# Order of scores, values and transposes inside an attention step of a two-layer transformer kernel

## The chip, the cores and the metric

The kernel is one program on one core of a Trainium2 chip. The metric is the device time of one execution in microseconds (us), median of three runs. TensorE (PE in the profile) does the matmuls and transposes, VectorE is DVE, ScalarE is ACT, GpSimd is POOL, SyncE is SP.

## The reference

Two layers run over 512 tokens of width 1024. The first is a mixer: a differential attention of four heads (two softmaxes per head, the second subtracted), and a sparse attention of eight heads with a compressed, a selected and a window branch; the second has a short convolution, a top-k attention of eight heads with shared keys and values, gates and a feed-forward part. The part that the change touches is this, for every attention, with 128-token query blocks under a causal mask:

```python
s = jnp.einsum('bhcqd,bhckd->bhcqk', qb, k) * scale - slopes * dist   # scores
s = jnp.where(dist >= 0, s, -jnp.inf)
p = jax.nn.softmax(s, axis=-1)
o = jnp.einsum('bhqk,bhkd->bhqd', p, v)                               # values
...
h = rms_norm(x, g); proj = h @ w_in; x = x + (mixed @ w_out)          # projections
```

Head width is 64 for queries and keys. Everything is float32; the projections are split in a high and a low part, so that each takes three matmuls (high times high, high times low, low times high).

## The kernel before

The kernel is a plan: a Python list of events is made first, then every engine's instruction stream is written by walking the same list, so each engine has its events in the same order, and semaphores tie the engines together. `project` emits slots. A slot is one call of `matmuls` (L1657): 6 matmuls of 128x128x512 in the two attentions of the first layer, 12 in that of the second. Before its matmuls a slot can emit one attention step (`attend`, through the function `before`), and after them `tick` lets due follow-up work go: pieces of the next weights' split, evacuations.

The attentions are lists of jobs. A job is one head of the differential attention with its two halves, or a pair of heads of the others, and some query blocks; `STEPS` makes blocks (0, 1), then (2,), then (3,). There are 12 jobs "diff", 28 jobs "nsa" (of which numbers 0, 7, 14 and 21 are the compressed branch and need no scores here) and 12 jobs "dsa". Step k does on TensorE, with `LAG` = 3:

- `score(job k)`, L1693: matmuls with 64 rows of contraction, the two halves c = 0, 1 on either half of the array's rows, in banks 4 and 5. It waits (`lg_done`) until DVE has read the scores of step k - 1.
- `values(job k - 4)`, L1737 in diff (128x128), L1760 in nsa and dsa (128x64: the two heads write either half of the output's partitions), L1752 for compressed jobs (also 128x64). It waits (`pt_done`) for ACT's copies of the transposes of step k - 1, made in buffers `PT`.
- `transpose(job k - 3)`, L1720 or L1713: 128x128. It waits for DVE's scaled probabilities (`p_done`, `scale_done`).

DVE's part of step k is the logits of job k (L1383, L1385: bank to buffer `L`, a ring of `LRING` = 7), which waits for the scores and, per half, for the transposes that free the ring's place; then the coefficients of job k - 1 (L1405 to L1415). ACT's part is the copies of job k - 3's transposes to `PT` (L1120) and then the exponentials of job k (L1127). In the projections beside an attention DVE also makes the low parts of the weights (L1539), and ACT the high parts (L1019).

The diff attention has 17 steps over 16 slots. nsa has 32 steps: 26 over 24 slots (steps 0 and 1 share a slot, and so do 13 and 14), and steps 26 to 31 in a tail without projections, where `heads_out` (L1888, four transposes) stands between steps. dsa has 16 steps, one in each of 16 slots.

Of the kernel before, what the change touches and what calls it, by code (L numbers as in the profile page):

```python
# [117 lines left out]
def build(nc, a, out):  # L118
# [83 lines left out]
    def tick():  # L202
        slot_now[0] += 1
        due = [p for p in pending if p[0] <= slot_now[0]]
        for p in due:
            pending.remove(p)
        for _, do in due:
            do()
# [424 lines left out]
    with ctx:  # L633
# [125 lines left out]
        def columns(job, i):  # L759
            return slice(job.offset(i), job.offset(i) + P * (i + 1))  # L760
# [57 lines left out]
        def wait_free(engine, waits):  # L818
            for name, value in waits:
                engine.wait_ge(by_name[name], value)  # L820
# [26 lines left out]
        def operands(job, c, i):  # L847

            rows = slice(DH * c, DH * c + DH)
            toks = slice(P * i, P * i + P)  # L850
            n = P * (i + 1)
            if job.which == "diff":
                return dq[rows, job.g, toks], dk[rows, job.g, 0:n]
            if job.which == "nsa":
                return nq[rows, job.g, toks], kd[rows, 2 * job.br + (job.g // 2 != c), 0:n]
            return q2[rows, job.g, toks], k2[rows, 0:n]
# [773 lines left out]
        def _(pe):  # L1630
# [48 lines left out]
            def score(job):  # L1679

                for c in range(2):
                    r = job.r + c
                    if r >= 2:
                        pe.wait_ge(lg_done, r - 1)
                if job.which == "diff" and job.first:
                    pe.wait_ge(norm_done, max(u.tiles[job.g % 2].normed for u in (dq_u[job.g // 2], dk_u[job.g // 2])))
                if job.which == "nsa" and job.first:
                    pe.wait_ge(kd_done, 2)
                    pe.wait_ge(norm_done, max(nk_u.tiles[1].normed, nq_u[job.g // 2].tiles[job.g % 2].normed))
                for i in job.blocks:  # L1690
                    for c in range(2):
                        q, k = operands(job, c, i)
                        ins = mm(bank[S_BANKS[c]][:, columns(job, i)], q, k, start=True, stop=True)  # L1693
                        if i == job.blocks[-1]:
                            ins.then_inc(s_done, 1)

            def transpose(job, enter):

                if enter is not None:
                    wait_free(pe, enter)  # L1700
                for c in range(job.nt):
                    t = job.t + c
                    if enter is not None and job.which != "diff":
                        pe.wait_ge(pt_done, job.t)
                    elif t >= job.nt:
                        pe.wait_ge(pt_done, t - job.nt + 1)
                    dst = bank[T_BANKS[c]]
                    if job.compressed:
                        h = 2 * job.g + c
                        pe.wait_ge(cmp_p_done, h // GROUP + 1)  # L1710
                        for j in range(NT):
                            o = P * (h % GROUP) + 32 * j
                            ins = nc.tensor.transpose(dst[0:NCMP, P * j:P * j + P], pc[:, h // GROUP, o:o + NCMP], ident)  # L1713
                    else:
                        if job.which == "diff":
                            pe.wait_ge(p_done, job.n + 1)
                        else:
                            pe.wait_ge(scale_done, 2 * job.pair + c + 1)
                        for o in range(0, job.width, P):
                            ins = nc.tensor.transpose(dst[:, o:o + P], L[:, (job.r + c) % LRING, o:o + P], ident)  # L1720
                    ins.then_inc(tr_done, 1)
# [42 lines left out]
            def attend(which, k, enter):  # L1764

                js = jobs[which]
                if which == "dsa" and k == 0:
                    pe.wait_ge(ix_relu, 3 * DSA_HEADS)
                    pe.wait_ge(sc_evac, q_u[1].tiles[-1].sc)
                    pe.wait_ge(ve_evac, kik_u.tiles[0].ve)  # L1770
                    pe.wait_ge(aux_copied, kik_u.tiles[1].copied)
                if which == "diff" and k == 0:
                    wait_free(pe, diff_enter)
                if k < len(js) and not js[k].compressed:
                    score(js[k])
                if 0 <= k - LAG - 1 < len(js):
                    values(js[k - LAG - 1], enter)
                if 0 <= k - LAG < len(js):
                    transpose(js[k - LAG], enter if k == LAG else None)

            def hidden(t, half):

                kv = t.idx
                if half == 0:
                    wait_free(pe, t.waits)
                    pe.wait_ge(flat_done, 2 * kv + 2)
                pe.wait_ge(w1_in[2 * kv + half], 32 if kv == 0 and half == 0 else 16)
                for q in range(NPAIR // 2):
                    for j in range(2):
                        ins = mm(bank[6][DH * j:DH * j + 2 * NCMP, 0:P], flat[:, kv, 8 * half + q, :],  # L1790
                                 cmp_w1[kv][half][:, q, P * j:P * j + P], start=half == 0 and q == 0,
                                 stop=half == 1 and q == NPAIR // 2 - 1, skip_group_check=True)
                if half == 1:
                    ins.then_inc(hid_mm, 1)
# [49 lines left out]
            for kind, e in plan:  # L1844
# [4 lines left out]
                if kind == "attend":  # L1849
                    attend(e["which"], e["k"], e["enter"])  # L1850
# [109 lines left out]
```

## Time and profile before

| | |
|---|---|
| median of 3 runs | 1083.24 us (1083.12 to 1084.18) |
| profiled execution, its own time | 1083.07 us |
| its span | 1081.3 us |
| TensorE busy | 1061.4 us, 98% |
| granted TensorE clock | 1.00 in all stretches listed below |

The profiled execution's time is 1.8 us over its span, and 0.2 us under the median. In the profile PE is the matmul side of TensorE. A matmul's recorded duration overlaps the next one's; what a matmul costs in a stream is the distance from its start to the next start. A busy PE therefore doesn't mean that nothing can be saved, and idle time is given only where it exceeds the overlap.

### The profile page before, as it was taken

How to read it: one execution, taken by the hardware profiler on the slowest of the kernel's cores; microseconds unless marked ns; L12 is line 12 of the kernel's file. 1: busy time of each engine (PE TensorE's matmuls, PEld its weight loads, DVE VectorE, ACT ScalarE, POOL GpSimd, SP SyncE). 2: the span in 40 equal slices, each digit the busy share in tenths (PEclk: the TensorE clock that was granted, in tenths of full speed). 3: DMA queues.
4: the chain of work that ended last, by engine and by line, in shares of the span. 5: the costliest groups of instructions: out<-in, count | busy, mean ns of one | idle time of the engine just before them, and what ended most of it. 6: DMA issues, size and time to landing. Idle time of an engine off the chain costs nothing.

```text
span 1081.3 us, 14192 instructions
## 1 busy us (share of the span) xinstructions
PE 1061.4 (98%) x5412; PEld 836.0 (77%) x5412; DVE 491.0 (45%) x1037; ACT 444.5 (41%) x781; POOL 409.1 (38%) x307
## 2 busy tenths in 40 slices
PE   8999999999999999999999999999999999999997
PEld 6777776766668877788767888888888888888886
DVE  4754688766661414898588146140000000032434
ACT  6333547676663423423365333351222122232532
POOL 3544530000226343454200145435453535365772
PEclk9999999999999999999999999999999999999999
DMA  9532221111104232223312132322323232322231
GB/s 293 180 96 78 79 72 46 40 40 40 40 2 156 70 117 78 78 78 96 100 40 79 49 108 78 117 76 80 116 78 116 78 116 78 116 78 98 80 115 78
DMA packets 83667, 96.09 MB, mean 89 GB/s; under 512 B 8089, under 2 KB 68722, under 8 KB 83610
## 3 DMA queue, kind: packets, MB, share of 16 engines
q1 hardware_dynamic: 83050, 93.20, 27.4%
q0 software_dynamic: 560, 2.12, 0.6%
q8 instruction: 37, 0.61, 0.2%
q14 instruction: 20, 0.16, 0.0%
HBM read 93.20 MB, written 2.12 MB: 88 GB/s over the span
## 4 chain that ended last, share of the span: by engine, by line
PE 94%; DVE 3%; issue 1%; ACT 1%; DMA 0%; DVEq 0%; SPq 0%; ACTq 0%
PE bank L1657 57%; PE bank L1929 22%; PE bank L1693 4%; PE bank L1720 3%; PE bank L1760 3%; PE bank L1672 1%; PE bank L1737 1%; PE bank L1910 1%; PE bank L1790 1%; PE bank L1865 1%; DVE L L1385 1%; DVE L L1383 0%; DVE zs L1517 0%; PE bank L1752 0%; PE bank L1713 0%
## 5 line engine op out<-in xcount | busy, mean ns | idle before, releaser
L954 POOL TENSOR_TENSOR w_lo<-raw,w_hi 128x512 fp32r<-128x512 f32 (+1 forms) x190 | 267.2, 1436 | 459.2 <-ACT w_hi L1019 446.6
L1657 PE MATMUL bank<-h_hi,w_hi 128*128 128x512 f32 (+1 forms) x584 | 236.5, 405 | 1.6 <-DVE h_lo L1581 1.6
L1657 PE MATMUL bank<-h_hi,w_lo 128*128 128x512 f32 (+1 forms) x584 | 228.2, 391 | 0.0
L1657 PE MATMUL bank<-h_lo,w_hi 128*128 128x512 f32 (+1 forms) x584 | 227.7, 390 | 0.0
L1019 ACT ACTIVATE w_hi<-raw 128x512 fp32r<-128x512 f32 (+3 forms) x94 | 112.4, 1221 | 123.8 <-PE bank L1657 120.7
L997 POOL TENSOR_TENSOR w_lo<-raw,w_hi 128x512 fp32r<-128x512 f32 x88 | 110.7, 1290 | 133.9 <-ACT w_hi L1221 67.0
L1929 PE MATMUL bank<-h_hi,w_hi 128*128 128x512 f32 x352 | 137.0, 389 | 0.9 <-DVE h_lo L1581 0.9
L1929 PE MATMUL bank<-h_lo,w_hi 128*128 128x512 f32 x352 | 137.0, 389 | 0.0
L1929 PE MATMUL bank<-h_hi,w_lo 128*128 128x512 f32 x352 | 137.0, 389 | 0.0
L1657 PEld LDWEIGHTS bank<-h_hi,w_hi 128*128 128x128 f32 (+1 forms) x584 | 109.3, 187 | 32.4 <-issue 7.4
L1657 PE MATMUL bank<-w_hi,h_hi 128*128 128x512 f32 x336 | 131.2, 391 | 0.0
L1657 PE MATMUL bank<-w_lo,h_hi 128*128 128x512 f32 x336 | 130.7, 389 | 0.0
L1657 PE MATMUL bank<-w_hi,h_lo 128*128 128x512 f32 x336 | 130.7, 389 | 0.0
L1657 PEld LDWEIGHTS bank<-h_hi,w_lo 128*128 128x128 f32 (+1 forms) x584 | 109.2, 187 | 24.1
L1657 PEld LDWEIGHTS bank<-h_lo,w_hi 128*128 128x128 f32 (+1 forms) x584 | 109.5, 187 | 21.9 <-issue 1.0
L1619 DVE TENSOR_TENSOR pool<-bank,L 128x512 f32 (+1 forms) x22 | 15.2, 692 | 216.0 <-PE bank L1929 216.0
L1929 PEld LDWEIGHTS bank<-h_hi,w_hi 128*128 128x128 f32 x352 | 66.1, 188 | 14.8 <-issue 1.1
L1929 PEld LDWEIGHTS bank<-h_hi,w_lo 128*128 128x128 f32 x352 | 66.1, 188 | 13.8
L1929 PEld LDWEIGHTS bank<-h_lo,w_hi 128*128 128x128 f32 x352 | 66.1, 188 | 13.7
L1127 ACT ACTIVATE L<-L,st 128x128 f32<-128x128 f32 (+3 forms) x128 | 70.4, 555 | 10.1 <-DVE st L1385 9.9
L1657 PEld LDWEIGHTS bank<-w_hi,h_hi 128*128 128x128 f32 x336 | 63.1, 188 | 13.5 <-issue 0.4
L1657 PEld LDWEIGHTS bank<-w_hi,h_lo 128*128 128x128 f32 x336 | 63.1, 188 | 13.3 <-issue 0.2
(185 smaller groups left out, 1232.3 us busy)
## 6 DMA issues: line engine op xcount, KB each, us to landing
raw<-in_w_in SPq DMA_DIRECT2D x30, 1024.0 KB, 5.3
raw<-in_w_ffn_gate SPq DMA_DIRECT2D x11, 1024.0 KB, 5.3
raw<-in_w_ffn_up SPq DMA_DIRECT2D x11, 1024.0 KB, 5.3
raw<-in_w_out SPq DMA_DIRECT2D x8, 1024.0 KB, 5.0
raw<-in_w_ffn_down SPq DMA_DIRECT2D x8, 1024.0 KB, 5.0
pool<-in_cmp_w SPq DMA_DIRECT2D x4, 1024.0 KB, 9.0
raw<-in_w_in SPq DMA_DIRECT2D x6, 512.0 KB, 5.3
raw<-in_w_ffn_down SPq DMA_DIRECT2D x4, 768.0 KB, 4.4
```

The costliest lines, as they stand in the source:

```text
L954: nc.gpsimd.tensor_tensor(w_lo[:, u.n % 2, cols], raw[:, u.n % 2, cols], w_hi[:, u.n % 2, cols].bitcast(F32), ALU.subtract).then_inc(lo_do ...
L997: nc.gpsimd.tensor_tensor(w_lo[:, n % 2, cols], raw[:, n % 2, cols], w_hi[:, n % 2, cols].bitcast(F32), ALU.subtract).then_inc(lo_done, 1)
L1019: act_fn(w_hi[:, u.n % 2, cols], raw[:, u.n % 2, cols], ACT.Copy).then_inc(hi_done, 1)
L1127: ins = act_fn(x, x, ACT.Exp, scale=-1.0, bias=stat(ST_MN, job, c, i), accum_out=stat(ST_SM, job, c, i))
L1385: ins = v.tensor_tensor_reduce(out=x, in0=src, in1=bias, scale=factor, scalar=3e38, op0=ALU.add, op1=ALU.min, accum_out=stat(ST_MN, job, c ...
L1619: v.tensor_tensor(x, bank[2 + j][:, :], L[:, j, :], ALU.mult).then_inc(act_done, 1)
L1657: ins = mm(bank[t.bank][0:t.m, :], stationary, moving, start=s and p == 0, stop=e and p == 2, skip_group_check=u.token)
L1672: mm(dst[:, :], ones, scratch(t), start=True, stop=True).then_inc(aux_done, 1)
L1693: ins = mm(bank[S_BANKS[c]][:, columns(job, i)], q, k, start=True, stop=True)
L1720: ins = nc.tensor.transpose(dst[:, o:o + P], L[:, (job.r + c) % LRING, o:o + P], ident)
L1760: ins = mm(O[DH * half:DH * half + DH, P * i:P * i + P], x, PT[:, (job.t + half) % PRING, o:o + P], start=dsa and j == 0, stop=j == i and ...
L1929: ins = mm(bank[2 * j + m][:, :], w[:, k, P * m:P * m + P], x[:, k, :], start=k == 0 and p == 0, stop=k == ND - 1 and p == 2)
```

## The change

Inside a step of any attention TensorE issues values, transposes, scores instead of scores, values, transposes. Nothing is added or removed on any engine, and the streams of DVE, ACT, POOL and SP are the same instructions in the same order.

```diff
                 if which == "diff" and k == 0:
                     wait_free(pe, diff_enter)
-                if k < len(js) and not js[k].compressed:
-                    score(js[k])
                 if 0 <= k - LAG - 1 < len(js):
                     values(js[k - LAG - 1], enter)
                 if 0 <= k - LAG < len(js):
                     transpose(js[k - LAG], enter if k == LAG else None)
+                if k < len(js) and not js[k].compressed:
+                    score(js[k])
```

## Rows read from the trace of the kernel before

**Rows 1.** The page, part 1: busy time, share of the span, instructions.

```profile
PE 1061.4 (98%) x5412; PEld 836.0 (77%) x5412; DVE 491.0 (45%) x1037; ACT 444.5 (41%) x781; POOL 409.1 (38%) x307
```

**Rows 2.** Windows: stretch, length, busy of PE, PEld, DVE, ACT, POOL, clock.

```profile
209.50:305.00 95.50, 93.23 (x673) 62.43 (x674) 63.28 (x233) 64.24 (x178) 5.43 (x4) 1.00 0.11 34
...
554.40:610.00 55.60, 55.60 (x386) 41.15 (x384) 37.18 (x105) 31.09 (x79) 0.00 (x0) 1.00 0.18 58
```

**Rows 3.** Waits of PE, whole span: total us, times, longest.

```profile
PE bank L1760 <- ACT PT L1120: 2.8, 5, 0.7
```

**Rows 4.** Timeline, PE, scores between projections: start, us, line, shape, count.

```profile
533.97 0.39 PE L1657 MATMUL bank<-h_hi,w_lo 128*128 128x512 f32 x1
534.29 0.93 PE L1693 MATMUL bank<-pool 64*128 64x128 f32 x8
535.14 0.50 PE L1657 MATMUL bank<-h_hi,w_hi 128*128 128x512 f32 x1
535.48 0.39 PE L1657 MATMUL bank<-h_lo,w_hi 128*128 128x512 f32 x1
```

**Rows 5.** Timeline, PE, nsa: step 7 (no scores), then step 8.

```profile
231.33 0.40 PE L1657 MATMUL bank<-h_hi,w_lo 128*128 128x512 f32 x1
231.66 1.09 PE L1760 MATMUL bank<-PT,pool 128*64 128x128 f32 x16
232.68 0.88 PE L1720 MATMUL bank<-const,L 128*128 128x128 f32 x6
233.31 0.47 PE L1657 MATMUL bank<-h_hi,w_hi 128*128 128x512 f32 x1
233.63 0.39 PE L1657 MATMUL bank<-h_lo,w_hi 128*128 128x512 f32 x1
...
234.88 0.93 PE L1693 MATMUL bank<-pool 64*128 64x128 f32 x8
235.73 0.88 PE L1760 MATMUL bank<-PT,pool 128*64 128x128 f32 x12
```

**Rows 6.** Timeline, PE, diff: four transposes in front of scores.

```profile
190.13 0.60 PE L1675 MATMUL bank<-const,zs 128*128 128x128 f32 x4
190.66 0.92 PE L1693 MATMUL bank<-pool 64*128 64x384 f32 x4
191.50 0.94 PE L1737 MATMUL bank<-pool,PT 128*128 128x128 f32 x6
192.27 0.49 PE L1720 MATMUL bank<-const,L 128*128 128x128 f32 x3
```

**Rows 7.** Timeline, PE, diff: a late step without scores.

```profile
203.17 0.83 PE L1737 MATMUL bank<-pool,PT 128*128 128x128 f32 x6
203.84 0.60 PE L1720 MATMUL bank<-const,L 128*128 128x128 f32 x4
204.19 0.48 PE L1657 MATMUL bank<-h_hi,w_hi 128*128 128x512 f32 x1
```

**Rows 8.** Timeline, nsa step 4; in brackets idle time and who ended it.

```profile
217.96 0.93 PE L1693 MATMUL bank<-pool 64*128 64x128 f32 x8
...
219.00 1.04 ACT L1120 ACTIVATE PT<-bank 31x512 f32<-31x512 f32 x2
...
220.14 1.08 PE L1752 MATMUL bank<-PT,vc 128*64 128x512 f32 x4 [1.26 <-issue]
```

**Rows 9.** Timeline, nsa steps 13 and 14, which share a slot.

```profile
257.72 1.09 ACT L1120 ACTIVATE PT<-bank 128x512 f32<-128x512 f32 x2 [1.62 <-PE bank L1720]
...
258.86 1.09 PE L1760 MATMUL bank<-PT,pool 128*64 128x128 f32 x16 [0.74 <-ACT PT L1120]
```

**Rows 10.** Timeline: the scores that waited beside other attention work.

```profile
310.25 1.13 PE L1693 MATMUL bank<-pool 64*128 64x512 f32 x4 [0.56 <-DVE st L1385]
...
547.15 0.93 PE L1693 MATMUL bank<-pool 64*128 64x128 f32 x8 [0.29 <-DVE st L1385]
...
551.90 0.92 PE L1693 MATMUL bank<-pool 64*128 64x384 f32 x4 [0.28 <-DVE st L1385]
```

## The prediction

> **What bounds the kernel now.** The page first: TensorE is busy 98% of the span and no other engine half of it [rows 1]. So a change of TensorE's order can do two things only: change the idle time before its instructions, or change what the instructions cost in their new neighbourhood. The table of windows says how much idle there is: in the nsa attention beside projections PE is busy 93.23 of 95.50 us, in the full part of dsa all of 55.60 [rows 2]. DVE and ACT are busy about two thirds of the nsa stretch, so they follow TensorE with room. The list of PE's waits and the timeline then name the single waits that are there to be won or lost [rows 3, 8 to 10]. Last, because there is so little idle time, the timeline is read for distances from start to start: what a block costs depends on the block in front of it [rows 4 to 7].
>
> **What the new order costs at the block borders.** Projections, transposes and diff's values use the whole array (128x128); scores use 64 rows; nsa's and dsa's values use 64 columns.
> - Scores of 8 matmuls between projections: the last projection matmul takes 0.32 us instead of 0.23 (the pitch of a projection, 0.23, is also the distance in mid-stream), the scores 0.85, and the first projection behind them 0.34 instead of 0.23 [rows 4]. Together 1.05 us.
> - The same scores in front of 64-column values cost 0.85 only: a projection in front of the values takes 0.33 without scores, so that border is paid anyway, and the values behind show no surcharge [rows 5]. The order before has the scores exactly there; it saves 0.20 us a step against scores standing alone.
> - In the new order the border transposes to projections becomes transposes to scores to projections. Four transposes in front of scores take 0.53 us [rows 6], four in front of a projection 0.35 [rows 7]; the first projection takes 0.32 behind transposes [rows 5] and 0.34 behind scores [rows 4]. That is 0.18 + 0.02 = 0.20 us more. Projections in front of values in place of scores are 0.33 in place of 0.32 [rows 4, 5], nothing. So a step with 64-column values gets 0.20 us longer. The two ways of reading agree.
> - In diff the values are 128x128: behind scores six of them take 0.77 [rows 6], behind a projection 0.67 [rows 7], and the projection in front of them no longer pays its 0.09. The 0.20 us comes back: a diff step costs the same.
>
> The Trainium skill has a rule that speaks against this change: changing the tiling mode, not only the tile, makes TensorE drain (TensorEngine Tiling (Array Packing), Key Properties). By that rule a nsa step passes four changes of mode instead of three, and a diff step two as before. The trace agrees that each such border costs about 0.1 us, but two more borders are charged in a nsa step and not one; by the count alone the sum below would be 2.5 us smaller, and that is one of the rivals.
>
> Steps with scores, values and transposes: nsa 4 to 27 without 7, 14, 21, of which 13 and the tail's surroundings (25 to 27) are priced apart, leaves 17; dsa 4 to 11 is 8. **25 x 0.20 = 5.0 us.** In each attention step 3 has transposes only; there the 0.20 is offset by the two 128x128 borders that go, and 0.05 remains (the transposes' first one, slower behind scores, gets faster; I take a bound between 0 and 0.1). Twice, as nsa's falls into a wait: **+0.1.**
>
> **What happens to the waits.** The order is a rotation: between a job's transposes and its values lie the same scores and projections as before, so ACT has as long for its copies. From scores(k) to scores(k + 1) lie the same blocks too, and DVE's second half of the logits no longer waits for the transposes behind the scores. Only the way from scores(k - 2) to transposes(k - 3), on which DVE makes the coefficients, gets shorter, by values, transposes and scores, about 2.5 us of some 8.5; DVE's own work is two thirds of the time [rows 2], so some 2.7 us a step, and it fits in the 6 us left. I cost new waits there at nothing; if that cover failed, each would be some tenths of a us, in some of the 37 steps that have scores and transposes.
> - nsa step 4: TensorE has its scores done at 218.8 and waits until 220.14 for ACT's copies of the compressed transposes, which begin only at 219.00 because ACT is behind with its own queue [rows 8]. Earlier transposes don't help. In the new order the values stand in front, wait until the same moment, and the scores come after: 0.85 us of work that lay inside the wait moves behind it. **+0.85** (between 0, if ACT comes as much earlier, and 0.85; its copies follow other ACT work without a pause, so I take the upper end).
> - nsa steps 13 and 14 share a slot, 14 has no scores: its values stand straight behind 13's transposes and wait 0.74 us for ACT's copies, which take 1.09 [rows 9]. Now the scores of 13 (four of 512, about 1.06) lie between, longer than the wait. **-0.74**, a sure gain.
> - dsa steps 3 and 4: the scores waited 0.29 and 0.28 for DVE [rows 10]. With transposes (0.6) and values (0.8) in front they don't. **-0.57.**
> - The tail of nsa, with steps 25 to 27 in front of it: the last scores waited 0.56 [rows 10], which goes. But here the values wait for ACT's copies four times (five times in all, 2.8 us, one being step 14's) [rows 3], so ACT and DVE set the pace: the last scores come about 1.5 us later than 310.25, their logits and exponentials partly with them, and with ACT in one queue the copies behind them. Bounds: -0.56 and, three borders paid and nothing won, +0.6. I take **+0.3**, as the chain that ends the tail runs through the scores that are late.
>
> The sum: 5.0 + 0.1 + 0.85 - 0.74 - 0.57 + 0.3 = +4.9 us. On the profiled execution's 1083.07 that is 1088.0, and on the median, which is 0.17 above, **1088.1 us**, 0.45% slower. No DMA is moved; the weight loads follow TensorE's progress. What comes after the attentions starts later by the same amount, since nothing else bounds it.
>
> **The rivals.**
> 1. A step pays one border more, not two: the scores' exit or their entry overlaps with its neighbour. 25 x 0.10 = 2.5 us less, 1085.6. For it: from the shapes alone there is one change of tile shape more in a step. (That is also the count by the rule of the Trainium skill named above.) Against it: scores alone 1.05, in front of values 0.85, which is 0.20 [rows 4, 5], and the 0.53 against 0.35 [rows 6, 7]. 8%.
> 2. The borders cost nothing in the new place, as weights of the next block can load while transposes run, and the waits go: +4.9 - 5.1 = -0.2, 1083.0; if ACT is also early at nsa step 4, 1082.2. This is the case on the other side: no slower, the point from which it decides being a surcharge of about 0.1 us a step (-0.2 + 25 x 0.1 = 2.3 us, 0.2%). For it: the waits are real, and DVE is released earlier from the ring. Against it: transposes in front of scores are in the trace and dear [rows 6]. 8%. Faster by over 0.2% (below 1081.1) would want more waits gone than the list has: 3% beside it.
> 3. New waits: the later scores push DVE's logits, coefficients and low parts back, transposes or ACT's copies come late in a good many of the 37 steps, or ACT's late copies hit the values in front of which nothing stands now. Speaking for it: ACT and DVE at two thirds [rows 2], and at nsa 4 and in the tail already behind. Against it: the rotation, and a margin of about a step. At 0.1 us in 30 steps, +3: 1091.1. 11%.
> My forecast holds 70%.
>
> **How the numbers follow.** A measurement of this kernel can tell about 0.2% from no change, 2.2 us. Forecast, rival 1 and rival 3 are slower: 70 + 8 + 11 = 89%, of which rival 1 (1085.6) lies near the edge of 1085.4 and gives up some: 87% slower, 10% the same, 3% faster. The forecast's own terms spread from 1086.4 (tail -0.56 instead of +0.3, step 4 at nothing) to 1088.7 (tail +0.6, small new waits); the range takes in rival 1 at the low end and half of rival 3 at the other: 1085.5 to 1089.7.
>
> **What would show it.** In the changed profile: six transposes in front of scores at about 0.80 us to the next start instead of 0.63, and 0.34 for the first projection matmul behind scores, in every nsa and dsa step; diff steps 4 to 11 as long as before (the projections in front of values at 0.23 and six values at 0.67); at nsa step 4 a wait of about 2 us in front of L1752 and the scores behind it; no wait at step 14, and none of the scores' waits at dsa 3 and 4; PE's total idle time about the same. The prediction is wrong if the transposes in front of scores keep 0.71 or less, or if waits of L1720 on DVE, or of L1760 on ACT, stand in steps where there are none now.

## The result

The changed kernel takes 1088.14 us (median of 5 runs, 1087.22 to 1089.68) against 1083.47 us before (5 runs): ratio 1.0046, 95% interval 1.0033 to 1.0058. It is slower by 4.7 us, where +4.9 us and 1088.1 us had been forecast. The profiled execution took 1089.68 us, the upper end, with a span of 1087.8 us; a second timing beside the experiments gave 1089.17 us (1087.37 to 1089.61, ratio 1.0052, 1.0038 to 1.0065). The spread of over 2 us is explained below.

The stages tell where the time went. Each is the distance between two starts in the timeline of PE; the clock is the granted one:

| profile of | first diff scores | diff, to first nsa scores | nsa, to first projection behind the tail | between | dsa, to first projection behind it | rest |
|---|---|---|---|---|---|---|
| before | 158.29 | 51.13 | 113.19 | 211.68 | 75.62 | 471.37 |
| changed | 158.97 | 51.17 | 118.01 | 211.72 | 76.48 | 471.40 |
| changed, second profile | 158.35 | 51.13 | 116.44 | 211.76 | 76.51 | 471.39 |

Diff stays, dsa gains 0.9 us, nsa 3.25 or 4.8, everything else stays. The stretch ahead of the first diff scores, which holds none of the changed code, differs by up to 0.7 us between profiles.

The windows of the changed profile (stretch, length, busy PE, PEld, DVE, ACT, POOL with the number of instructions, clock, DMA) answer to [rows 2]:

```profile
209.50:305.00 95.50, 93.29 (x648) 61.32 (x646) 58.86 (x219) 63.30 (x172) 5.31 (x4) 0.98 0.10 35
...
560.00:616.00 56.00, 56.00 (x379) 40.69 (x379) 37.19 (x107) 31.56 (x77) 0.00 (x0) 1.00 0.18 57
```

TensorE is as busy as before while it gets less done: 648 matmuls in the nsa stretch where there were 673. So over the stretch it isn't waiting more; its instructions cost more. And the clock column says 0.98 where it was 1.00.

The timeline of PE in the changed kernel, nsa steps 7 and 8, answers to [rows 4, 5]:

```profile
235.24 1.09 PE L1760 MATMUL bank<-PT,pool 128*64 128x128 f32 x16
236.26 0.88 PE L1720 MATMUL bank<-const,L 128*128 128x128 f32 x6
236.90 0.47 PE L1657 MATMUL bank<-h_hi,w_hi 128*128 128x512 f32 x1
237.21 0.39 PE L1657 MATMUL bank<-h_lo,w_hi 128*128 128x512 f32 x1
...
238.46 0.88 PE L1760 MATMUL bank<-PT,pool 128*64 128x128 f32 x12
239.26 0.88 PE L1720 MATMUL bank<-const,L 128*128 128x128 f32 x6
240.07 0.93 PE L1693 MATMUL bank<-pool 64*128 64x128 f32 x8
240.93 0.50 PE L1657 MATMUL bank<-h_hi,w_hi 128*128 128x512 f32 x1
241.26 0.40 PE L1657 MATMUL bank<-h_lo,w_hi 128*128 128x512 f32 x1
```

Two steps of one kernel side by side: six transposes take 0.64 us to the next start in front of projections (236.26 to 236.90) and 0.81 in front of scores (239.26 to 240.07); the first projection takes 0.31 behind transposes and 0.33 behind scores. The recorded duration, 0.88, is the same in both: only the distances of the starts show the cost.

A diff step of the changed kernel, answering to [rows 6, 7]:

```profile
172.37 0.39 PE L1657 MATMUL bank<-h_hi,w_lo 128*128 128x512 f32 x1
172.60 0.83 PE L1737 MATMUL bank<-pool,PT 128*128 128x128 f32 x6
173.27 0.60 PE L1720 MATMUL bank<-const,L 128*128 128x128 f32 x4
173.80 1.13 PE L1693 MATMUL bank<-pool 64*128 64x512 f32 x4
174.86 0.50 PE L1657 MATMUL bank<-h_hi,w_hi 128*128 128x512 f32 x1
```

Four transposes take 0.53 in front of scores, as in [rows 6]; that is 0.18 more than in front of a projection. Six values take 0.67 now and not 0.77, and the projection in front of them takes 0.23 (172.37 to 172.60) where it took 0.33 in front of scores. The gains and the loss even out.

Nsa step 4, answering to [rows 8]:

```profile
218.44 0.39 PE L1657 MATMUL bank<-h_hi,w_lo 128*128 128x512 f32 x1
...
219.73 1.05 ACT L1120 ACTIVATE PT<-bank 31x512 f32<-31x512 f32 x2
...
220.88 1.08 PE L1752 MATMUL bank<-PT,vc 128*64 128x512 f32 x4 [2.04 <-issue]
221.88 1.51 PE L1720 MATMUL bank<-const,L 128*128 128x128 f32 x6
...
223.33 1.66 PE L1693 MATMUL bank<-pool 64*128 64x128 f32 x8
224.91 0.70 PE L1657 MATMUL bank<-h_hi,w_hi 128*128 128x512 f32 x1
```

The wait grew from 1.26 to 2.04 us and ended 10.73 us behind the first nsa scores, exactly as before. But six transposes then took 1.45 us and eight scores 1.58, nearly twice 0.81 and 0.86. The windows name the reason:

```profile
218.00:222.00 4.00, 1.96 (x9) 0.71 (x8) 2.39 (x8) 4.00 (x11) 0.00 (x0) 0.99 0.00 0
222.00:225.30 3.30, 3.30 (x15) 2.32 (x16) 0.29 (x3) 1.69 (x5) 0.00 (x0) 0.50 0.00 0
225.30:230.00 4.70, 4.70 (x32) 3.13 (x32) 3.96 (x17) 3.35 (x12) 0.00 (x0) 0.99 0.01 3
```

The granted clock was 0.50 (the 1.2 GHz level) between about 222 and 225.3 us. Nothing of this is in the profile before, whose clock is 1.00 there. In the second profile of the changed kernel the wait is the same 2.04 us and the clock doesn't fall (timeline, then windows):

```profile
220.21 1.08 PE L1752 MATMUL bank<-PT,vc 128*64 128x512 f32 x4 [2.04 <-issue]
221.22 0.87 PE L1720 MATMUL bank<-const,L 128*128 128x128 f32 x6
222.03 0.93 PE L1693 MATMUL bank<-pool 64*128 64x128 f32 x8
222.88 0.50 PE L1657 MATMUL bank<-h_hi,w_hi 128*128 128x512 f32 x1
...
222.00:225.30 3.30, 3.30 (x28) 2.22 (x27) 2.25 (x12) 2.42 (x10) 0.00 (x0) 1.00 0.00 0
```

Here nsa is 116.44 long and not 118.01. That is 1.57 us for a fall of the clock which one profile has and the other hasn't; 0.62 of the 2.2 us between the two profiled spans (1087.8 and 1085.6) lie ahead of the first diff scores. How often the clock falls can only be guessed from the times: the ten runs of the changed kernel are 1087.2, 1087.4, 1087.4, 1087.8, 1088.1, 1089.0, 1089.2, 1089.6, 1089.6 and 1089.7.

Steps 13 and 14 (answering to [rows 9]), and dsa step 3 (to [rows 10]):

```profile
260.56 1.09 PE L1720 MATMUL bank<-const,L 128*128 128x128 f32 x8
261.59 1.13 PE L1693 MATMUL bank<-pool 64*128 64x512 f32 x4
262.65 1.09 PE L1760 MATMUL bank<-PT,pool 128*64 128x128 f32 x16
...
552.27 0.82 PE L1720 MATMUL bank<-const,L 128*128 128x128 f32 x6
553.01 0.93 PE L1693 MATMUL bank<-pool 64*128 64x128 f32 x8
```

No wait stands at either, nor at dsa step 4. Finally, who waits for the two moved blocks, from the views of lines L1720 and L1693. Before:

```profile
  ACT PT L1120: 54.7, 44
  DVE L L1385: 8.8, 13
...
  DVE L L1385: 17.6, 13
  DVE L L1383: 13.0, 7
```

and changed:

```profile
  ACT PT L1120: 18.6, 25
...
  DVE L L1385: 40.6, 31
  DVE L L1383: 17.1, 8
```

ACT waits 36 us less for transposes, DVE 27 us more for scores and no longer for transposes. Neither turns into waits of TensorE: it waits 2.4 us for DVE in front of scores (3.5 before) and 2.1 for ACT's copies (2.8 before).

### The profile page after: what moved, and what is told of

Read it like the earlier page. It is cut to its first block, busy times and chain, and to the rows that moved or that the text cites. A ratio compares the mean times of both kernels' runs of the same rounds, so it can differ in the third digit from the quotient of the medians.

```text
span 1087.8 us, 14192 instructions
## 1 busy us (share of the span) xinstructions
PE 1068.3 (98%) x5412; PEld 838.4 (77%) x5412; DVE 491.3 (45%) x1037; ACT 447.6 (41%) x781; POOL 407.7 (37%) x307
## 4 chain that ended last, share of the span: by engine, by line
PE 96%; DVE 1%; ACT 1%; issue 1%; DMA 0%; DVEq 0%; SPq 0%; ACTq 0%
PE bank L1657 58%; PE bank L1929 22%; PE bank L1693 4%; PE bank L1720 3%; PE bank L1760 3%; PE bank L1672 1%; PE bank L1910 1%; PE bank L1737 1%; PE bank L1790 1%; PE bank L1865 1%; DMA xres<-in_x 0%; DVE zs L1517 0%; PE bank L1752 0%; PE bank L1713 0%; PE bank L1835 0%
```

## The experiments

Three theories. **A**: a step with 64-column values pays 0.20 us at the borders of its scores, plus and minus the single waits. **B**, the rival: the scores come later for DVE and ACT, and TensorE waits for them. **C**, formed after the result: the longer wait at nsa step 4 lets the clock fall in some executions. Where no other edit is shown, a kernel changes only which steps take the new order:

```diff
+                late = ...            # which == "dsa", or the step, as named
-                if k < len(js) and not js[k].compressed:
+                if not late and k < len(js) and not js[k].compressed:
                     score(js[k])
                 ...values, transposes...
+                if late and k < len(js) and not js[k].compressed:
+                    score(js[k])
```

**New order in dsa alone** (`late = which == "dsa"`).

> New order in dsa alone, old order in diff and nsa. Theory A (each step with 64-column values pays 0.20 us at the borders of its scores, and the waits go at dsa steps 3 and 4): 8 x 0.20 + 0.05 - 0.45 to -0.57 = +1.1 to +1.2 us against before, every step from 5 to 11 longer by 0.20, no new wait of TensorE. Theory B (the loss is DVE and ACT coming late because they get the scores later; the borders are paid either way): TensorE waits in front of transposes or values in dsa, steps without such a wait as long as before.

Measured: 1084.03 us (11 runs) against 1083.26 (29 runs), ratio 1.0007 (0.9998 to 1.0016); in the profile diff 51.05, nsa 113.20, dsa 76.46, that is +0.84 us in dsa and nothing to speak of elsewhere. The expectation of +1.1 to +1.2 was too high, as the two waits gave back more than was counted (see dsa steps 3 and 4 below). The time alone can't tell it from no change; the stage can. PE's waits for ACT's copies stay 2.8 us in five places, those for DVE fall from 3.5 to 2.9. No wait came, so B fails here.

**New order in nsa step 4 alone** (`late = which == "nsa" and k == 4`).

> New order in nsa step 4 alone. Theory A: the wait in front of the compressed values grows from 1.26 to about 2 us and ends at the same moment, +0.85 for the scores behind it and +0.20 at the borders, +1.05 us. Theory C (the clock): the longer wait is also what lowers TensorE's granted clock to 0.5 for about 3.4 us behind it in the changed kernel, worth up to 1.5 us more, so +1.05 to +2.6 us from this one step, and more than that in no other place. Against C: a clock of 1.00 all through and +1.05.

Measured: 1085.64 us (11 runs, 1084.21 to 1086.60), ratio 1.0019 (1.0010 to 1.0028). Nsa is 115.76 long, +2.57 us from one step. The windows behind the wait, which is 2.11 us here:

```profile
220.00:224.00 4.00, 3.97 (x18) 2.17 (x18) 0.34 (x1) 2.84 (x7) 0.00 (x0) 0.57 0.00 0
```

A and C together: from the start of the values to the next projections it is 4.25 us, where the changed kernel takes 2.67 without the fall (220.21 to 222.88). So 1.58 of the 2.57 us are the clock, and 0.99 are left for the scores behind the wait and their borders. The eleven times fall in two groups: four from 1084.21 to 1084.91, with mean clocks of 0.998 and 0.999, and seven from 1085.48 to 1086.60, all with 0.997, which no run of the kernel before shows.

**New order everywhere but in nsa step 4** (`late = not (which == "nsa" and k == 4)`).

> New order everywhere but in nsa step 4. Theory A: the changed kernel less 1.05 us. Theory C: less up to 2.6 us, and a granted clock of 1.00 from 210 to 230 us. So 1086.3 to 1086.9 against before's 1083.5 under A with C, 1087.0 under A alone. Theory B has no opinion on this step.

Measured: 1086.54 us (7 runs, 1086.23 to 1087.56), ratio 1.0030 (1.0019 to 1.0041). Nsa is 115.37, 2.64 less than in the first profile of the changed kernel, 1.07 less than in the second. The wait is 1.17 us and the clock holds. In PE's timeline:

```profile
220.55 1.08 PE L1752 MATMUL bank<-PT,vc 128*64 128x512 f32 x4 [1.17 <-issue]
```

and in the windows:

```profile
222.00:225.30 3.30, 3.30 (x28) 2.49 (x26) 1.77 (x8) 3.30 (x13) 0.00 (x0) 1.00 0.02 5
```

**Values, scores, transposes.**

```diff
-                if k < len(js) and not js[k].compressed:
-                    score(js[k])
                 if 0 <= k - LAG - 1 < len(js):
                     values(js[k - LAG - 1], enter)
+                if k < len(js) and not js[k].compressed:
+                    score(js[k])
                 if 0 <= k - LAG < len(js):
                     transpose(js[k - LAG], enter if k == LAG else None)
```

> A third order: values, scores, transposes. Scores touch 64-column values again, so Theory A says that the border cost of a step is that of before: steps as long as before (about 4.0 us in nsa with 6 transposes and 8 scores), total +0.3 to +0.9 us for the scores moved behind the wait at nsa step 4, and up to 1.5 us more if the clock falls there. Theory B (scores late for DVE): they are later by the values, half as much as in the changed kernel, so about half of the loss, +2 to +2.5 us, as waits of TensorE in many steps.

Measured: 1084.72 us (11 runs), ratio 1.0009 (1.0000 to 1.0018); two runs are at 1082.43 and 1082.59, nine from 1084.13 to 1084.89. In the profile diff is 50.65 (-0.48), dsa 75.16 (-0.46), nsa 115.05 (+1.86, with the fall of the clock behind nsa step 4, which has its values in front here too). The window of the fall, and the same step 8:

```profile
221.00:224.00 3.00, 3.00 (x17) 2.31 (x16) 0.97 (x7) 1.21 (x4) 0.00 (x0) 0.50 0.00 0
...
236.91 0.88 PE L1760 MATMUL bank<-PT,pool 128*64 128x128 f32 x12
237.71 0.93 PE L1693 MATMUL bank<-pool 64*128 64x128 f32 x8
238.57 0.87 PE L1720 MATMUL bank<-const,L 128*128 128x128 f32 x6
239.20 0.47 PE L1657 MATMUL bank<-h_hi,w_hi 128*128 128x512 f32 x1
```

Here the transposes take 0.63 again and the first projection stays at 0.31: with scores touching 64-column values on the other side, the 0.20 us is gone. The scores are late for DVE by the values, and B's +2 us isn't there as waits of TensorE. The nine upper and two lower runs fit theory C: without the 1.57 us of the fall the stages would add up to -0.6 us, and the two lower runs are 0.7 and 0.8 us under the kernel before. Against A: it had the step 4 and its clock right but foresaw no gain in dsa and diff. Most of dsa's is the wait in front of the scores of step 4, which goes here too. In diff the rows are:

```profile
172.09 0.83 PE L1737 MATMUL bank<-pool,PT 128*128 128x128 f32 x6
172.85 1.13 PE L1693 MATMUL bank<-pool 64*128 64x512 f32 x4
173.91 0.66 PE L1720 MATMUL bank<-const,L 128*128 128x128 f32 x4
174.32 0.47 PE L1657 MATMUL bank<-h_hi,w_hi 128*128 128x512 f32 x1
```

Six values take 0.76 in front of scores (0.09 over [rows 7]), four transposes 0.41 behind them (0.06 over), and the projections on either side pay nothing for the scores; scores between values and transposes cost about 0.06 us a step less than scores in front of values.

**Filling the wait.** The changed kernel, with small matmuls in front of the values of nsa step 4:

```diff
+                if which == "nsa" and k == 4:
+                    pe.wait_ge(lg_done, js[4].r)
+                    for _ in range(16):
+                        mm(bank[S_BANKS[0]][:, 0:P], ident, ident, start=True, stop=True)
```

> The changed kernel, with 16 small matmuls (identity by identity, into a scores' bank that is free, no result used) in front of the values of nsa step 4, where TensorE waited 2.0 us. Theory C (the clock falls because TensorE stands still there): the clock stays at 1.00, transposes and scores of that step take 0.80 and 0.86 us instead of 1.44 and 1.58, the values start no later, and the kernel is 1.5 to 2 us faster than the changed one in its slow group, about 1087.2, with one group of times. Against C: the fall is still there, as it has another cause than the standstill.

Measured: 1089.27 us (5 runs, 1088.77 to 1089.69), ratio 1.0054 (1.0040 to 1.0068). As a remedy it failed, 2.1 us over the expectation: I had taken a 128-column matmul for one instruction where the trace counts two of 0.11 us, so the filling took 3.75 us and the values began 1.55 late. But the clock was 1.00 in all windows from 209 to 230 us, and the five runs lie within 0.9 us. Half the filling, `range(8)`:

> As the run with filling matmuls, but 8 instead of 16: these took 3.74 us there (each is done in two passes of 0.11 us) and pushed the values 1.5 us back; 8 take 1.9 us and fit into the wait of 2.0 to 2.4 us. Theory C: the values start at the same moment as in the changed kernel (10.7 us behind the first nsa scores), the clock stays at 1.00, nsa takes 116.4 us as in the profile of the changed kernel whose clock did not fall, and all times lie in one group near 1087.4. Against C: times near 1089 with a clock of 0.997 in some executions.

Measured: 1087.37 us (5 runs, 1087.12 to 1088.22), ratio 1.0037 (1.0024 to 1.0051). Its timeline and windows:

```profile
218.94 2.03 PE L1780 MATMUL bank<-const 128*128 128x128 f32 x16
221.12 1.08 PE L1752 MATMUL bank<-PT,vc 128*64 128x512 f32 x4 [0.16 <-issue]
...
216.00:220.00 4.00, 4.00 (x24) 2.62 (x22) 2.62 (x10) 3.96 (x10) 0.00 (x0) 1.00 0.01 2
220.00:224.00 4.00, 3.84 (x28) 2.37 (x27) 1.54 (x5) 3.70 (x10) 0.00 (x0) 1.00 0.00 0
```

The values start 10.73 us behind the first nsa scores, nsa is 116.44: the same as in the second profile of the changed kernel. More work, none of it useful, and the upper group of times is absent. One profile at 1.00 proves little, as the second profile of the changed kernel is at 1.00 without any filling. The times say more: five runs with this filling and five with the longer one, none with a mean clock under 0.998 and none split in two groups, against ten runs of the changed kernel, half of them from 1089.0 up. The filling takes the standstill away and nothing else, so without the standstill the clock doesn't fall; the standstill alone doesn't decide it, since the same 2.04 us was followed by a fall in one profile and by none in the other.

**The changed kernel timed again**, beside the filled one.

> The changed kernel itself, timed once more beside the others. If the granted clock falls behind nsa step 4 in some executions and not in others, its times fall in two groups about 1.5 to 2.2 us apart, the upper with a mean clock of 0.997 to 0.998, the lower with 0.999, near 1089 and 1087.3.

Measured: 1087.37, 1087.38, 1089.17, 1089.60, 1089.61. The gap is there, with mean clocks of 0.999 in the lower two and 0.997 to 0.998 in the upper three (0.998 also stands in many runs of the kernel before, so it tells nothing by itself). The first five runs are less clearly split.

**The new order where a wait goes** (`late = (which, k) in (("nsa", 13), ("dsa", 3), ("dsa", 4))`).

> Old order everywhere, new order in nsa step 13 and dsa steps 3 and 4 alone, the three steps where a wait goes. Theory A with the waits as priced: -0.79 in nsa, -0.45 in dsa, so -1.2 us against before, 1082.0. Theory B: these steps lose or gain nothing, 1083.3.

Measured: 1081.92 us (11 runs) against 1083.28 (20 runs), ratio 0.9989 (0.9980 to 0.9998). Nsa 112.38 (-0.81), dsa 75.13 (-0.49). So the gains of the prediction at these three steps are real and can be had alone.

**Each step its order.** Values, scores, transposes; but scores first in nsa step 4, and last in nsa step 13 and dsa step 3.

```diff
+                def scores_now(at):
+                    place = 1
+                    if (which, k) == ("nsa", 4):
+                        place = 0
+                    if (which, k) in (("nsa", 13), ("dsa", 3)):
+                        place = 2
+                    if at == place and k < len(js) and not js[k].compressed:
+                        score(js[k])
```

`scores_now(0)` stands in front of the values, `scores_now(1)` behind them and `scores_now(2)` behind the transposes.

> Values, scores, transposes in all steps but three: nsa step 4 keeps scores first, nsa step 13 and dsa step 3 have scores last. Theory A: diff -0.48 and dsa -0.46 as in the run of values, scores, transposes, dsa step 3 another -0.3, nsa -0.7 (that run's +1.86 less the 2.57 of step 4) and step 13 another -0.8: -2.7 us in all, 1080.6. If the clock theory or the price of step 4 is wrong, nsa comes out 1 to 2 us longer than that.

Measured: 1080.76 us (10 runs, 1080.32 to 1083.06), ratio 0.9980 (0.9970 to 0.9989). Diff 50.67, nsa 111.81 (-1.38), dsa 74.86. This is the fastest of all, 2.5 us under the kernel before and 7.4 under the changed one by the medians. Nsa fell short of the -1.5 of its expectation by 0.1 us. One of the ten runs is at 1083.06 with a mean clock of 0.997; it left no trace, so whether the clock fell in it, and where, is open.

## Why the prediction held, and where it didn't

The mechanism of the borders, the sign and the time came out as forecast, but the agreement to 0.1 us is partly luck: terms that were too high made up for one that was missing.

- **The borders, +0.20 a step.** Measured as foretold: transposes in front of scores 0.81 instead of 0.64, the first projection 0.33 instead of 0.31, the diff step unchanged. In dsa 8 steps with it, less the waits, give +0.86 to +0.89. No wait stands there, and in the order values, scores, transposes the 0.20 is gone though the scores are still later than before: it is the neighbourhood and not the lateness. The rule of the Trainium skill that a change of tiling mode drains TensorE (TensorEngine Tiling (Array Packing), Key Properties) points the right way, and the trace agrees: scores between transposes and projections pay on both sides. Counted as borders alone it would have given half of it (rival 1).
- **Diff, +0.05.** Measured 0.00 and +0.04.
- **Nsa step 4, +0.85 and its 0.20.** Measured 1.03 us with the clock at 1.00 (from the first nsa scores to the projections behind step 4: 12.37 before, 13.40 in the second profile), and 1.07 by the kernel that leaves this step alone. Of the 1.03, 0.06 are step 3's border. The wait ended at the same moment, as ACT's own queue sets it.
- **What the longer wait does to the clock.** Missing from the sum. It cost 1.57 us in the profile that has it (118.01 against 116.44). The Trainium skill says that TensorE's clock is gated by how busy the engine has lately been (TensorE: Matmul & The Clock Gate, Part 1: The HAM clock gate). The trace agrees in this: the clock was at 0.50 in three of the four profiles with a standstill of 2.04 or 2.11 us at this place, not in the five whose wait there was 1.17 to 1.26 us, and not in the two where it was filled. The length of a wait alone doesn't decide it: one of 2.7 to 2.8 us at the very start of the program left the clock at 1.00 in every profile. What decides between two executions with the same wait is not shown. I had seen the wait grow to 2 us and costed it as time only.
- **Nsa steps 13 and 14, -0.74.** Measured -0.79 from the projections in front of step 13 to those behind step 14 (6.92 before, 6.13 now; the border is in it), and -0.81 alone.
- **Dsa steps 3 and 4, -0.57.** Sized too small: dsa as a whole gained 0.86 to 0.89 where the terms gave 1.6 + 0.05 - 0.57 = 1.08. The profile's idle time in front of scores, 0.28, starts at the recorded end of the projection, later than the next start could have been: the projection in front of the scores of step 4 took 0.67 us to their start where 0.32 is normal, so 0.35 was to be had and not 0.28. At step 3 it was 0.36 and not 0.29 in the same way; with both, the terms give 0.94.
- **The tail, +0.3.** Measured 0.0: from the projections of step 24 to those behind the tail 21.91 us in both. The scores' wait of 0.56 went, the wait of the values at 313.95 went, another grew from 0.34 to 0.76, and the borders took the rest. Here I took a middle between two bounds.
- **New waits, at nothing.** Right. PE's waits for ACT's copies are 2.1 us in three places instead of 2.8 in five; ACT's and DVE's waits shifted by tens of us at no cost to TensorE.

The three stages together: predicted +4.9; measured 0.0 + 3.25 + 0.89 = +4.1 with the clock up, +5.7 with the fall. The nsa terms gave 3.86 for 3.25: besides the tail, step 6 lost a small wait in front of its scores (0.18 us by the distance of starts) that I had not listed, and steps 4 and 14 account for the remaining 0.13. The median lies between the two levels, as it would if the fall occurs in about half of the executions; only the two profiles show it directly.

## What to carry to other kernels

When one engine is busy all the time, price a reordering by the distances of starts at each kind of border (who stands in front, who behind), not by instruction durations, which hide it; in this kernel blocks that use a part of the array were cheapest next to each other. A block moved from inside an engine's wait to behind it costs its full length, and the wait it leaves longer can cost again by the clock. No order need hold for all steps of a loop that is unrolled anyway: the best kernel here has three.

## What the runs showed of the hardware that I had not expected

- The granted clock fell to 0.50 behind a standstill of only 2.0 us in a stream that was otherwise dense, and by the times in about half of the executions of the same program. With eight useless matmuls in the gap no run took over 1088.2 us, where the upper five of ten were at 1089.0 to 1089.7 without them.
- Scores (64 rows) between full-array values and full-array transposes cost 0.06 us a step less than in front of the values: a transpose behind scores pays 0.06, a value or a projection about 0.10.
